# The last pair-attention pipeline starts inside the projection stage, and one and a half weight matrices of the second layer's second expert are loaded during its mixer

## The edit

Two parts. In the last layer the pair units' buffers exist from the projection stage on (the projection's short-lived tiles now lie inside the probabilities' buffer), the separate pair stage is gone, and its scores 0 and 1 are issued between pieces of the seventh projection. The Silu of the memory gate moves behind unit 8. In the second layer all of chunk 4 (w3 of expert 1) and the first half of chunk 3 (w1 of expert 1) are loaded by four DMAs from GpSimd during the mixer, into tiles that are free there; chunk 4 leaves the ring's list, chunk 3 keeps a slot with a half load. Cut to its core:

```diff
-        spare_parts = ((4, 5), (5,))
+        spare_parts = ((4, 5), (5, 4))
+        begun = ({}, {3: 4})
 ...
+                        k0 = begun[layer].get(3 * e + part, 0)
+                        if k0:
+                            chunks.append((nk, width, [("rows from", k0, src[:, k0 * width:nk * width]...)]))
 ...  # gla_stage: the second layer's mixer
+                    @block.gpsimd
+                    def _(pool):
+                        matrices = [expert_part(1, 1, part)[2] for part in (1, 0)]
+                        pool.wait_ge(ada_kept.sem, 5)
+                        pool.dma_start(scattered_rows[0][0], matrices[0][:, 0:4 * FE]).then_inc(begun_in[0].up(16), 16)
+                        pool.wait_ge(att_ready.sem, att_ready.at(1))
+                        pool.dma_start(scattered_rows[1][0], matrices[1][:, 0:2 * FE]).then_inc(begun_in[1].up(16), 16)
+                        pool.wait_ge(o_ready.sem, o_ready.at(2))
+                        pool.dma_start(scattered_rows[0][1], matrices[0][:, 4 * FE:8 * FE]).then_inc(begun_in[0].up(16), 16)
+                        pool.wait_ge(work.x_added.sem, work.x_added.at(4))
+                        pool.dma_start(scattered_rows[1][1], matrices[1][:, 2 * FE:4 * FE]).then_inc(begun_in[1].up(16), 16)
 ...  # nsa_layer: order of VectorE's work
-                    compress_vector(dve)
+                    compress_vector[0](dve)
+                    work.bias_and_low(dve, 0)
+                    compress_vector[1](dve)
+                    work.bias_and_low(dve, 1)
+                    work.weigh(dve, 0)
+                    work.weigh(dve, 1)
+                    work.bias_and_low(dve, 2)
+                    work.keep_compressed(dve)
+                    work.bias_and_low(dve, 3)
+                    work.vector(dve)
 ...
-                def silu_and_exponentials(act):
-                    silu_of(mq[:, 2:4, :])(act)
-                    exponentials(act)
+                def first_scores(u):
+                    def between(pe):
+                        pe.wait_ge(halves_in.sem, halves_in.at(64))
+                        pe.wait_ge(evacuated_nsa.sem, evacuated_nsa.at((4, 6)[u]))
+                        work.scores(pe, u)
+                    return between
+                def tensor_last(pe):
+                    for u in (2, 3):
+                        pe.wait_ge(shifted.sem, shifted.at(u - 1))
+                        work.scores(pe, u)
+                    pe.wait_ge(evacuated_nsa.sem, evacuated_nsa.at(7))
+                    work.tensor(pe)          # compressed transposes, then the units
+                def silu_and_exponentials(act):
+                    act.wait_ge(evacuated_nsa.sem, evacuated_nsa.n)
+                    nc.scalar.activation(zT[:, :, :], zT[:, :, :], ACT.Silu).then_inc(silu_done.up(), 1)
+                    exponentials(act)
+                    work.exps(act, 0)
+                    work.exps(act, 1)
+                def memory_gates(act):
+                    act.wait_ge(evacuated_nsa.sem, evacuated_nsa.n)
+                    nc.scalar.activation(mq[:, 2:4, :], mq[:, 2:4, :], ACT.Silu).then_inc(silu_done.up(), 1)
+                def scalar_last(act):
+                    work.exps(act, 2)
+                    work.scalar(act, {8: memory_gates})
-                              pairs=3, tensor_work={4: first_operands}, between={5: {1: turn_hidden, 3: second_products}, 6: {1: compressed_scores}},
-                              scalar_work={..., 5: silu_of(zT[:, :, :]), 6: silu_and_exponentials},
+                              pairs=3, pair_of=(0, 1, 2, 0, 2, 1, 2), tensor_work={4: first_operands},
+                              between={5: {1: turn_hidden, 3: second_products}, 6: {1: compressed_scores, 2: first_scores(0), 3: first_scores(1)}},
+                              scalar_work={..., 5: silu_and_exponentials},
+                              tensor_last=tensor_last, scalar_last=scalar_last, gpsimd_work=work.gpsimd)
-                pair_attention(units, zeros, cmp_v)
```

More of the change, by code:

```diff
@@ L378, in load_chunk @@
             for at, n, src in chunks[c][2]:
-                dst = whole_slot(c) if at is None else slot(c)[:, :, at:at + n]
+                dst = whole_slot(c) if at is None else slot(c)[:, n:, :] if at == "rows from" else slot(c)[:, :, at:at + n]
                 sp.dma_start(dst, src).then_inc(landed[c % RING].up(16), 16)
@@ L798, in project_stage @@
         def project_stage(c0, plan, src, pairs=4, tensor_work=None, scalar_work=None, vector_work=None, at=None, scalar_first=None,
-                          between=None):
+                          between=None, pair_of=None, tensor_last=None, scalar_last=None, gpsimd_work=None):
+            pair_of = pair_of or [j % pairs for j in range(len(plan))]
             at = at or [c0 + j for j in range(len(plan))]
@@ L819, in _ @@
                         arrived(pe, at[j])
-                        if j >= pairs:
-                            pe.wait_ge(evacuated.sem, evacuated.at(j - pairs + 1))
+                        before = [i for i in range(j) if pair_of[i] == pair_of[j]]
+                        if before:
+                            pe.wait_ge(evacuated.sem, evacuated.at(before[-1] + 1))
                         inside = {"between": between[j]} if between and j in between else {}
-                        project[kind](pe, at[j], pair[j % pairs], src, **inside).then_inc(chunk_used.up(), 1)
+                        project[kind](pe, at[j], pair[pair_of[j]], src, **inside).then_inc(chunk_used.up(), 1)
                         if tensor_work and j in tensor_work:
                             tensor_work[j](pe)
+                    if tensor_last:
+                        tensor_last(pe)
                 @block.scalar
@@ L833, in _ @@
                         act.wait_ge(chunk_used.sem, used0 + j + 1)
-                        for d, s, scale in evacuate(pair[j % pairs]):
+                        for d, s, scale in evacuate(pair[pair_of[j]]):
                             ins = nc.scalar.activation(d, s, ACT.Copy, scale=scale)
@@ L838, in _ @@
                             scalar_work[j](act)
+                    if scalar_last:
+                        scalar_last(act)
                 @block.vector
@@ L2088, in spans, with pieces_of @@
                     return list(zip(edges[:-1], edges[1:]))
+                def pieces_of(a):
+                    return [a[:, k * FE:(k + 1) * FE] for k in range(a.shape[1] // FE)]
                 def weights(pair, q):
@@ L2094, in weights @@
                         n = 3 * (2 * pair + q) + part
-                        if n in spare_parts[layer]:
-                            nk = expert_part(layer, n // 3, part)[0]
-                            found.append(spare[spare_parts[layer].index(n)].rearrange("p (k n) -> p k n", k=nk))
-                        else:
-                            found.append(slot(chunk_of(n // 3, part)))
+                        nk = expert_part(layer, n // 3, part)[0]
+                        if layer and n == 4:
+                            found.append([piece for part_of in scattered_rows[0] for piece in pieces_of(part_of)])
+                        elif n in spare_parts[layer]:
+                            whole_part = spare[spare_parts[layer].index(n)].rearrange("p (k n) -> p k n", k=nk)
+                            found.append([whole_part[:, k, :] for k in range(nk)])
+                        else:
+                            in_ring = slot(chunk_of(n // 3, part))
+                            found.append([in_ring[:, k, :] for k in range(nk)])
+                            if n in begun[layer]:
+                                found[-1][0:begun[layer][n]] = [piece for part_of in scattered_rows[1] for piece in pieces_of(part_of)]
                     return found
@@ L2104, in weights_in @@
                     n = 3 * (2 * pair + q) + part
+                    if layer and n == 4:
+                        pe.wait_ge(begun_in[0].sem, begun_in[0].n)
+                        return
                     if n in spare_parts[layer]:
@@ L2108, in weights_in @@
                         return
+                    if n in begun[layer]:
+                        pe.wait_ge(begun_in[1].sem, begun_in[1].n)
                     c = chunk_of(2 * pair + q, part)
@@ L2561, in _, with gla_stage @@
                         norm_vector(dve)
-        def gla_stage(taken, parts, xn, room, spare, extra, spare_loads, after):
+        def gla_stage(taken, parts, xn, room, spare, extra, spare_loads, scattered_rows, after):
             DV = D // H
@@ L3305, in nsa_layer @@
                 st_c = st.enter_context(ExitStack())
[L3306 to L3311, removed]
+                probs = sb(st_c, "pair_probs", [P, 4, 4, T])
+                zeros = sb(st_c, "no_bias", [P, T])
+                room = [probs[:, n, :, :].rearrange("p a s -> p (a s)") for n in range(4)]
+                pairT = room[0].rearrange("p (a s) -> p a s", a=KV)
```

(157 more changed lines are left out.)

225 lines of the change are left out of this document (43 added, 182 removed).

## The program it belongs to

```python
# layer 1 (the second): gated linear attention, then the experts
x = x + gt_m * gla_mixer(h, gla_w_in, ...)
x = x + gt_f * hier_moe(h, ..., exp_w1[layer], exp_w3[layer], exp_w2[layer])   # 32 experts, 1024 -> 512 -> 1024

def nsa_layer(x, mem, norm_g, w_in, pe_k, ...):            # the last layer
    h = rms_norm_2(x, norm_g) @ w_in
    q, kv, gate_logits, z, qm, zm = split_cols_2(h, NSA_IN_SPLITS)
    ...
    k_cmp = compress_tokens(kc, pe_k, phik_w1, phik_w2)
    o_cmp, p_cmp = compressed_attention(q, k_cmp, v_cmp, slopes)
    o_slc = selected_attention(q, ks, vs, p_cmp, slopes)
    o_win, _ = banded_attention(q, kw, vw, slopes, WIN_SIZE - 1, 1)
    o = gates[..., 0:1] * o_cmp + gates[..., 1:2] * o_slc + gates[..., 2:3] * o_win
    ym = memory_attention(qm, rms_norm_2(mem, mem_norm_g), w_mem_kv)
    y = jnp.concatenate([o * jax.nn.silu(z), ym * jax.nn.silu(zm)], axis=-1)
    return x + (y.astype(x.dtype) @ w_out)
```

## The kernel as it stood

| | |
|---|---|
| median of 3 runs | 1978.67 us (1976.19 to 1979.97) |
| the profiled execution: its own time, its span | 1977.64 us, 1975.9 us |
| PE, DVE, ACT, POOL busy | 84%, 30%, 18%, 5% of the span |
| chain that ended last | PE 52%, DMA 37%, of which 33% loads of expert weights |
| PE idle before the expert products (both layers), for DMA | 180.6 us of 182.7 |
| an expert chunk | 2,048 KB, 189 loads in all |

### One profiled run, no edit

The page is one execution under the profiler, slowest core; times in us unless marked ns, Lnnn a source line. Parts: engine busy times, 40 slices in busy tenths (PEclk is TensorE's granted clock), DMA queues, the critical chain, the costliest instruction groups (busy, mean ns, idle before and its releaser), DMA issues.

```text
span 1975.9 us, 26457 instructions
## 1 busy us (share of the span) xinstructions
PE 1655.1 (84%) x11217; PEld 1020.4 (52%) x11217; DVE 590.4 (30%) x1532; ACT 363.4 (18%) x828; POOL 108.5 (5%) x114
## 2 busy tenths in 40 slices
PE   6998889877666767999878776687799999899998
PEld 4747754433333333654545333353368884558764
DVE  2694632211111112762311111111142051511172
ACT  1113212100000001323311000010111132311171
POOL 1001000100000000000000000000100000000050
PEclk9998998988988889999898888988799999999999
DMA  9979127999999999774799999999984344056100
GB/s 375 371 233 327 54 97 307 427 428 429 428 428 429 428 427 406 271 263 177 287 427 422 427 428 428 424 427 428 420 289 170 128 145 148 1 153 233 65 1 32
DMA packets 136743, 582.34 MB, mean 295 GB/s; under 512 B 28012, under 2 KB 39380, under 8 KB 110936
## 3 DMA queue, kind: packets, MB, share of 16 engines
q1 hardware_dynamic: 110432, 558.49, 70.3%
q10 hardware_dynamic: 20600, 10.21, 1.9%
q0 software_dynamic: 5632, 12.53, 1.9%
HBM read 571.41 MB, written 13.11 MB: 296 GB/s over the span
## 4 chain that ended last, share of the span: by engine, by line
PE 52%; DMA 37%; DVE 4%; issue 2%; ACT 2%; PEld 1%; PEldq 0%; ACTq 0%; SPq 0%; DVEq 0%; POOL 0%
DMA ring<-in_exp_w_dram 33%; PE bank L781 14%; PE bank L921 6%; PE bank L2268 5%; PE bank L768 5%; PE bank L2646 3%; DMA ring<-in_even_w_in_dram 3%; PE bank L2329 2%; PE bank L2632 2%; PE bank L2274 1%; DMA ring<-in_hawk_w_mem_kv_dram 1%; PE bank L3430 1%; PE bank L2134 1%; PE bank L3457 1%; PE bank L3476 1%
## 5 line engine op out<-in xcount | busy, mean ns | idle before, releaser
L2268 PE MATMUL bank<-ring,hidden_room 128*32 128x512 f32 x2032 | 294.2, 703 | 182.7 <-DMA ring<-in_exp_w_dram 180.6
L781 PE MATMUL bank<-hT,ring 128*128 128x256 f32 x1344 | 294.8, 381 | 4.2 <-ACTq L167 2.3
L781 PEld LDWEIGHTS bank<-hT,ring 128*128 128x128 f32 x1344 | 255.8, 191 | 41.0 <-issue 3.2
L2268 PEld LDWEIGHTS bank<-ring,hidden_room 128*32 128x32 f32 x2032 | 64.3, 120 | 337.6 <-DMA ring<-in_exp_w_dram 181.4
L2529 DVE COPY hidden_room<-bank 128x512 f32<-128x512 f32 x64 | 44.3, 692 | 536.8 <-PE bank L2268 536.8
L2329 PE MATMUL bank<-ring,hidden_room 128*32 128x256 f32 x1984 | 147.4, 447 | 45.1 <-DMA ring<-in_exp_w_dram 30.9
L2274 PEld LDWEIGHTS bank<-kc,hidden_room 128*128 128x128 f32 x1024 | 130.8, 200 | 71.1 <-issue 63.6
L2274 PE MATMUL bank<-kc,hidden_room 128*128 128x32 f32 x1024 | 138.3, 280 | 3.0 <-DVE hidden_room L2529 1.6
L2436 ACT COPY hidden_room<-bank 128x512 f32<-128x512 f32 x64 | 37.5, 585 | 480.7 <-PE bank L2268 480.7
L2240 POOL DMA_INDIRECT expert_out<-hidden_room,route_spots x60 | 58.5, 975 | 1136.9 <-DVE hidden_room L2542 1107.2
L2329 PEld LDWEIGHTS bank<-ring,hidden_room 128*32 128x32 f32 x1984 | 70.5, 124 | 92.5 <-issue 53.5
(11 more groups left out here) (611 smaller groups left out, 1848.0 us busy)
## 6 DMA issues: line engine op xcount, KB each, us to landing
ring<-in_exp_w_dram SPq DMA_DIRECT2D x189, 2048.0 KB, 26.8
ring<-in_ada_w_dram SPq DMA_DIRECT2D x24, 2048.0 KB, 16.4
ring<-in_hawk_w_in_dram SPq DMA_DIRECT2D x15, 2048.0 KB, 8.7
ring<-in_even_w_in_dram SPq DMA_DIRECT2D x7, 2048.0 KB, 21.7
ring<-in_gla_w_in_dram SPq DMA_DIRECT2D x6, 2048.0 KB, 19.0
ring<-in_nsa_w_in_dram SPq DMA_DIRECT2D x5, 2048.0 KB, 7.8
ring<-in_even_w_out_dram SPq DMA_DIRECT2D x2, 2048.0 KB, 15.1
expert_out<-kc POOLq DMA_DIRECT2D x8, 512.0 KB, 9.0
```

Source lines behind the costliest of these rows:

```text
L781: last = nc.tensor.matmul(pair[m // 2][0:rows, (m % 2) * T:(m % 2 + 1) * T], w[:, k, m * P:m * P + rows], src[:, k, :], start=(k == 0), st ...
L2268: last = nc.tensor.matmul(dst[quarters[k % NQ], :], own[:, q, k % 2, k // 2, :], w[:, k, :], start=(k < NQ), stop=(k >= KD - NQ))
```

## Forecast, written ahead of the run

The last layer was taken as bound by TensorE and its hand-overs, the second layer's experts by loading. Gains of 8 us (9 less 1) and 4.5 us, together 12.5, turn 1978.7 into 1966 us, between 1960.5 and 1971.5.

## Measured

The edit saved 0.55% of the run time.

| | before | after |
|---|---|---|
| median of 5 runs | 1978.67 us (1976.19 to 1981.24) | 1967.88 us (1965.06 to 1971.21) |
| ratio, 95% interval | | 0.9945 (0.9933 to 0.9956) |
| the profiled execution: its own time, its span | 1977.64 us, 1975.9 us | 1971.21 us, 1969.5 us |

The ratio is a gain of 10.9 us, between 8.7 and 13.3.

What follows compares the result with a forecast made beforehand.

Steps and rivals of the forecast that it cites:

- 8 us from the last layer: Last layer: 9 us removed between seventh projection and first transposes, less 1 us given back by ScalarE; net 8 us.
- 4.5 from the experts: Second layer's experts, bound by loading: one load of 4.9 us less, about half a microsecond lost to a bubble.
- The pause before the pair units shrinks from 13.1 to about 4 us, and the scores of units 0 and 1 only move: Last layer, behind the seventh projection: 9 us removed; 1 us of TensorE work for scores 0 and 1 only moves.
- the early start of units 0 and 1: Last layer: units 0 and 1 are scored, exponentiated and normalized under the seventh projection's last pieces; part of the 9 us.
- ScalarE gives back 1 us for two more table loads behind unit 8: Last layer: Silu behind unit 8 costs ScalarE about 3 us, mostly hidden by the three-deep pipeline; 1 us counted.
- One load less behind the first freed slot, 4.9 us, less 0.5 for a bubble: Second layer's experts: ring holds one chunk more by 970.3 us, saving 4.9 us; expert 1 frees one slot, leaving 4.5.
- The saved half matrix is worth nothing: Second layer's experts: the saved half falls before 970.3 us, when the queue rests anyway, so it gains nothing.
- The strongest way to slower: Last layer's pair stage: clock granted at 0.83 stretches some 90 us by 18, giving about 1984 us; slower had chance 0.03.

## Review

### Why the prediction was right, and where its steps missed

The prediction was 1966 us, 8 us from the last layer and 4.5 from the experts; the kernel took 1967.88, and the two parts, run alone, gained 7.3 us (ratio 0.9963, interval 0.9950 to 0.9977) and 4.9 us (0.9975, 0.9966 to 0.9985). The main cause is the shorter way from the last projection to the pair units, 13.1 us down to 2.7; the second is one weight load of 4.9 us less in a stage that loads at 424 to 428 GB/s throughout. The last layer's 8 us were near the truth partly by luck: its terms were off in both directions.

- *The pause before the pair units shrinks from 13.1 to about 4 us, and the scores of units 0 and 1 only move.* Near in sum, wrong in its split. Behind the projection only 2.7 us remained, not 4; but the moved scores cost 1.7 us inside the projection, where TensorE has no gap (two of 0.63 us, and 0.4 more): from the compressed scores to the projection's end 17.7 us passed, and 16.0 in the kernel with only the loads changed. Together 4.4, so 8.7 us less and not 9. Work that moves from a pause into a busy stretch is not free.
- *What carries it.* The one thing that the prediction named as going under the projection was the early start of units 0 and 1. With their scores put behind the projection and the rest of the change kept, the last layer was only 1.1 us longer (70.42 against 69.28 us, and 76.05 before). The gain is mostly the order of work: the memory gate's Silu, a table load, the compressed exponentials and the weights behind them used to stand between the projection and the first scores, 6.4 us with copies and meeting. The chain of waits before (start us, us, what):

```profile
1872.35 1.09 ACT nsa_mem_q_gate L835 x2
...
1873.47 0.63 ACT nsa_mem_q_gate L3567
1874.10 1.29 ACTq L167
1875.40 0.64 ACT gates L3629
...
1877.49 0.70 DVE gates L3666
...
1878.68 2.08 PE bank L3430 x8
```

  The copies of the memory query (the first of these rows) still stand there after; the rest runs under the projection or behind unit 8, and the meeting is gone.
- *ScalarE gives back 1 us for two more table loads behind unit 8.* That was too much: it gave back 0.3, as from the first transposes to the output projection 48.93 us passed after and 48.66 before. ScalarE's timeline after shows the loads (start us, us):

```profile
1900.07 1.28 ACT L3470 ACT_TABLE_LOAD   x1
1901.37 0.63 ACT L3470 ACTIVATE nsa_mem_q_gate<-nsa_mem_q_gate 128x512 f32<-128x512 f32 x1
1901.90 0.57 ACT L3618 COPY hT<-bank 128x512 f32<-128x512 f32 x1
1902.49 1.28 ACT L3611 ACT_TABLE_LOAD   x1
```

  They add 2.56 us to an engine that was busy nearly all the time (5.00 us of 5 from 1905 to 1910), but TensorE lost only 0.4 us in that stretch (busy 4.56). The Trainium skill's "ScalarE: Activation LUTs", section "What ACT_TABLE_LOAD costs", gives about 1283 ns for one load; the trace agrees (1.28 us).
- *The clock in the last layer* was no term of the sum. TensorE fell to half speed (1.2 instead of 2.4 GHz; granted clock 0.50 from 1864 to 1866 us after) for a few us inside the last projection in the traces of the change and of all four experiments, and not in the one trace of before. That costs 1.7 us (12.31 us for the 48 products where they stand in one piece, 10.63 before), which is why the traces of before and after differ by only 6.8 us there. Against the kernel with only the loads changed, which has the same stretch, the last layer gains 77.74 - 69.28 = 8.5 us.
- *One load less behind the first freed slot, 4.9 us, less 0.5 for a bubble.* Right but for the bubble: from the first freed slot to the last expert's w1 450.2 and 450.1 us with the old loads, 444.1 to 446.1 in four kernels with a load less, 5.2 less on average. In the mixer ahead of it those four were 1.7 us longer, which the last section takes up. The bubble did not come; the traffic shows no gap, and by the prediction's own figures the next slot came free 0.3 us before the fourth load ended.
- *The saved half matrix is worth nothing.* Right: with that half loaded through the ring again the kernel took 1968.46 us and the same stretch 444.2. The ring's loads had all landed by 964 us, and the first slot came free only at 976.
- *The strongest way to slower*, a lower clock in the pair units, did not happen: the granted clock was 1.00 from 1879 to 1928 us.

### What to carry to other kernels

In a stage bound by loading through a ring, as here, the bytes that count are those loaded after the first slot comes free: an advance load paid when it removed a whole slot's load from behind that point, and saved nothing where the queue rested anyway. At a seam between two stages, read the chain for what stands on the way although nobody behind needs it yet (a gate's Silu, a table load, a stage's meeting); moving that gave 7.3 of 8.5 us here, starting the next stage's first products early 1.1. Where a change has two independent parts, run each alone: the sum of the two gains shows whether they meet.

### What the runs showed of the hardware

The pause cost more than its length in products: TensorE came out of it at half speed. Windows before, around the first scores:

```profile
1873.00:1877.00 4.00, 0.00 (x0) 0.00 (x0) 0.91 (x2) 2.98 (x4) 0.00 (x0) 0.95 0.00 0
1877.00:1880.00 3.00, 1.32 (x6) 1.14 (x8) 1.38 (x5) 0.00 (x0) 0.00 (x0) 0.50 0.00 0
```

And after, in the same stretches:

```profile
1873.00:1877.00 4.00, 4.00 (x21) 3.26 (x22) 1.46 (x12) 2.08 (x9) 2.00 (x2) 1.00 0.00 0
1877.00:1880.00 3.00, 2.02 (x16) 1.24 (x14) 2.54 (x18) 2.47 (x12) 0.07 (x1) 1.00 0.00 0
```

Behind 6.4 us without a product (1872.3 to 1878.7) the first scores ran at 0.50 (1.2 GHz) and eight of them took 2.08 us; without the pause eight take 1.13. That fits the Trainium skill's "TensorE: Matmul & The Clock Gate", section "What's actually happening", by which the array's clock is halved when it has been idle and released by activity. The other half-speed stretch, 1.7 us dear, came in five of six traces right behind the 64 short products of the compressed scores, with TensorE busy throughout, so idleness does not explain it; what sets it off was not tried.

A stretch of the same price lies in the second layer's mixer, behind 32 products of one column, and it bears on what the loads in advance are worth. From the mixer's first product to expert 0's w1 171.1 us pass in the two kernels without these loads, and 172.8 in the four with them. In three of the four the clock fell before the first of these loads was issued. In the kernel with scores 0 and 1 put back behind the projection (windows, then GpSimd's timeline):

```profile
886.50:887.00 0.50, 0.50 (x2) 0.44 (x3) 0.47 (x3) 0.00 (x0) 0.00 (x0) 0.60 1.08 377
887.00:887.50 0.50, 0.50 (x2) 0.35 (x2) 0.50 (x1) 0.00 (x0) 0.39 (x1) 0.50 0.92 377
...
887.11 0.59 POOL L2661 DMA_DIRECT2D gates<-in_exp_w_dram  x1 [120.47 <-DVE mod L661]
```

With the change it fell just before 894 us and the first load was issued at 894.18; without the half matrix it fell at 822 us, some 70 us ahead of the first load. Only in the kernel with the loads alone did it fall behind the issue (891.81), by less than 1 us. So the loads need not be the cause, but whether it is chance that both kernels without them lack the stretch, these runs do not show. If it came with the loads, they would be worth 1.7 us less than the 5.2 of the loading; the whole kernel's gain from them, 4.9 us (3.0 to 6.7), allows both.

The mixer begins at 795 to 802 us in the six traces, at 794.9, 799.9 and 802.0 in three whose code up to there is the same, and the second layer's experts begin at 967 to 975. A difference of two spans of one execution each says little below some 7 us; lengths between two landmarks agreed within 0.02 us in the last layer (three kernels that have it alike: 69.28, 69.29, 69.28) and within about 2 us in the loading (444.1 to 446.1 in the four with a load less).
